# Fill matmuls on TensorE during the routing of both expert layers of an mLSTM and attention trunk

### Which function is being tuned?

```python
def rmsnorm(x, g):
    xf = x.astype(jnp.float32)
    y = xf * lax.rsqrt(jnp.mean(xf * xf, axis=-1, keepdims=True) + EPS)
    return (y * g.astype(jnp.float32)).astype(x.dtype)
...
def hier_moe(h, w_group, b_group, w_router, b_router, w_gate, w_up, w_down):
    """Two-level MoE: top-1 expert group, then top-2 experts inside that group."""
    shp = h.shape
    x = h.reshape(-1, D_MODEL)
    T = x.shape[0]
    f32 = jnp.float32
    gl = (x @ w_group).astype(f32) + b_group.astype(f32)
    top_g = jnp.argmax(gl, axis=-1)
    p_g = jnp.take_along_axis(jax.nn.softmax(gl, axis=-1), top_g[:, None], axis=-1)
    el = ((x @ w_router).astype(f32) + b_router.astype(f32)).reshape(T, N_GROUPS, EXP_PER_GROUP)
    el_g = jnp.take_along_axis(el, top_g[:, None, None], axis=1)[:, 0]
    top_v, top_i = lax.top_k(el_g, TOP_K_IN_GROUP)
    p_e = jax.nn.softmax(top_v, axis=-1) * p_g
    eidx = top_g[:, None] * EXP_PER_GROUP + top_i
    gates = (jax.nn.one_hot(eidx, N_EXPERTS, dtype=f32) * p_e[..., None]).sum(1).astype(x.dtype)
    y = jnp.zeros_like(x)
    for grp in range(N_GROUPS):
        sl = slice(grp * EXP_PER_GROUP, (grp + 1) * EXP_PER_GROUP)
        hg = jnp.einsum('td,edf->tef', x, w_gate[sl])
        hu = jnp.einsum('td,edf->tef', x, w_up[sl])
        act = jax.nn.silu(hg) * hu * gates[:, sl, None]
        y = y + jnp.einsum('tef,efd->td', act, w_down[sl])
    return y.reshape(shp)
...
    for l in range(DEPTH):
        if l < N_A_LAYERS:
            h = h + mlstm_mixer(rmsnorm(h, norm_mix[l]), m_w_in[l], m_b_gate[l], m_g_out[l], m_w_out[l])
        else:
            if l == N_A_LAYERS:
                k_sh, v_sh, F_sh = shared_kv(h, kv_norm, kv_w, kv_b_f, k_norm)
                h = h[:, N_META:]
            j = l - N_A_LAYERS
            h = h + fox_mixer(rmsnorm(h, norm_mix[l]), f_w_q[j], f_q_norm[j], f_w_o[j], k_sh, v_sh, F_sh)
        h = h + hier_moe(rmsnorm(h, norm_ffn[l]), moe_w_group[l], moe_b_group[l], moe_w_router[l],
                         moe_b_router[l], moe_w_gate[l], moe_w_up[l], moe_w_down[l])
    return h
```

### What was edited?

VectorE now signals once the logits have been read out of PSUM bank 3. TensorE gets a helper that issues fp32 matmuls of 128 columns into bank 3, columns 384 to 511, from two constants; nothing reads them. It is called at three places in each expert layer: after the row transposes, once the logits are read (17 matmuls in layer 0, 21 in layer 1); once ScalarE has read the transposed rows, ahead of the row numbers (18); and after the four broadcasts, ahead of the transposes of the first gathered rows (8).

```diff
--- before.py
+++ after.py
@@ -242,7 +242,7 @@
 
         LAYER0 = {"xs_written": 48, "idx_ready": 3, "tx_done": 16, "ktot_ready": 1, "lgT_ready": 1, "lg_tr":
                   1, "rs_ffn": 1, "xr_tr": 6, "gl_sub": 1, "gl_exp": 1, "v_sub": 1, "v_exp": 1, "xr_read":
-                  1, "bc_mm": 4, "bc_ready": 4, "xT_read": 8, "xT_read0": 8, "gu_done": 8, "silu_done": 8,
+                  1, "lg_read": 1, "bc_mm": 4, "bc_ready": 4, "xT_read": 8, "xT_read0": 8, "gu_done": 8, "silu_done": 8,
                   "act_ready": 8, "down_done": 8, "y_read0": 8, "y_read1": 8, "eall_ready": 1, "pos_mm": 1,
                   "sel_ready": 4, "idx_mm": 3, "tok4_ready": 1, "row4_mm": 1, "row4_ready": 1, "at_done": 8,
                   "at_read": 8, "comb_ready": 8, "c_done": 64, "x_in0": 48, "x_in1": 48, "x_in2": 32}
@@ -840,7 +840,8 @@
                 for t, _, _ in tiles:
                     ins = dve.scalar_tensor_tensor(lg[:, t, :], bank[3][:, t * RW:t * RW + NG + NE], rs[:, t:t + 1],
                                                    b_rt[:, l, :], ALU.mult, ALU.add)
-                link(ins)
+                ins.then_inc(sem("lg_read"), 1)
+                dve.wait_ge(*in_layer("lg_read", l, 1))
                 link(dve.tensor_reduce(gmn, gl, AX.X, ALU.max))
                 first_max(og[:, 0:nt, :], gl, gmn)
                 dve.tensor_tensor(t4n, gl, gmn.to_broadcast(bc3), ALU.subtract).then_inc(sem("gl_sub"), 1)
@@ -1323,6 +1324,13 @@
                 for tile in tiles[1:]:
                     stream_rows(*tile)
 
+                def keep_busy(n_):
+
+                    for _ in range(n_):
+                        pe.matmul(bank[3][:, 3 * P:4 * P], ones_f[:, :], ident[:, :], start=True, stop=True)
+
+                pe.wait_ge(*in_layer("lg_read", l, 1))
+                keep_busy(17 if l == 0 else 21)
                 pe.wait_ge(*in_layer("eall_ready", l, 1))
                 for t in [t for t, _, _ in tiles] + [3]:
                     terms = [(q, onesb) for q in range(min(t, nt))]
@@ -1345,6 +1353,7 @@
                     ins.then_inc(sem("idx_mm"), 1)
 
                 pe.wait_ge(*in_layer("xr_read", l, 1))
+                keep_busy(18)
                 rows_of_slots(1, 0, (0, 1))
                 rows_of_slots(2, 1, (2, 3))
                 pe.wait_ge(*in_layer("tok4_ready", l, 1))
@@ -1355,6 +1364,7 @@
                 for r in range(4):
                     pe.matmul(bank[4 + r][:, 0:n], sel4[:, r, :], row4[:, 0:n], start=True, stop=True) \
                         .then_inc(sem("bc_mm"), 1)
+                keep_busy(8)
 
                 def rows_to_cols(b, half):
                     if half == 0:
```

### What did one profiled run look like?

How to read it: one execution, slowest core, us unless ns; L and a number is a source line. 1 busy time by engine, 2 the same in 40 slices (tenths; PEclk the granted TensorE clock), 3 DMA queues, 4 the chain that set the end, 5 groups by cost and what they waited for, 6 DMA issues and landing times.

```text
span 693.2 us, 7668 instructions
## 1 busy us (share of the span) xinstructions
PE 636.0 (92%) x2933; PEld 391.7 (57%) x2933; DVE 205.7 (30%) x602; ACT 143.5 (21%) x396; POOL 30.0 (4%) x56
## 2 busy tenths in 40 slices
PE   6889999999958899999988999999997589999994
PEld 3567877777644444555446777777765334344431
DVE  2233011222045143444444333333312611212311
ACT  1112012322041011111032333333212301111110
POOL 4000000000002000000001000000000300000000
PEclk9999899999985999999999999999999589999998
DMA  9996132213333669999996505131334358999921
GB/s 288 274 276 215 61 126 85 95 61 121 122 125 122 273 282 413 420 423 418 360 348 225 183 1 182 38 147 61 121 122 152 129 210 333 408 422 420 420 113 62
DMA packets 59113, 150.03 MB, mean 216 GB/s; under 512 B 10082, under 2 KB 42914, under 8 KB 46786
## 3 DMA queue, kind: packets, MB, share of 16 engines
q1 hardware_dynamic: 55554, 136.71, 53.4%
q0 software_dynamic: 2912, 10.64, 4.5%
q10 hardware_dynamic: 608, 2.16, 0.8%
HBM read 146.27 MB, written 3.23 MB: 216 GB/s over the span
## 4 chain that ended last, share of the span: by engine, by line
PE 83%; DMA 6%; DVE 5%; ACT 2%; issue 2%; SPq 1%; ACTq 0%; DVEq 0%
PE bank L1169 34%; PE bank L1387 15%; PE bank L1411 7%; DMA ring<-in_moe_w_up 6%; PE bank L1426 3%; PE bank L1430 3%; PE bank L1264 3%; PE bank L1369 2%; PE bank L1178 1%; PE bank L1548 1%; PE bank L1535 1%; PE bank L1356 1%; PE bank L1196 1%; PE bank L1577 1%; PE bank L1300 1%
## 5 line engine op out<-in xcount | busy, mean ns | idle before, releaser
L1169 PE MATMUL bank<-xT,ring 128*128 128x272 f32 x640 | 158.4, 404 | 5.2 <-ACT qk_area L518 3.0
L1169 PEld LDWEIGHTS bank<-xT,ring 128*128 128x128 f32 x640 | 123.6, 196 | 32.9 <-issue 6.4
L1387 PE MATMUL bank<-ring,gate_area 128*64 128x512 f32 x512 | 119.7, 622 | 7.6 <-ACT gate_area L617 2.6
L1387 PEld LDWEIGHTS bank<-ring,gate_area 128*64 128x64 f32 x512 | 39.8, 143 | 81.5 <-issue 81.5
L1169 PE MATMUL bank<-tok,ring 128*128 128x272 f32 (+1 forms) x256 | 61.0, 391 | 0.6 <-DVE tok L1153 0.6
L1411 PE MATMUL bank<-ring,gate_area 128*64 128x512 f32 x256 | 57.9, 593 | 0.0
L1169 PEld LDWEIGHTS bank<-tok,ring 128*128 128x128 f32 x256 | 47.4, 190 | 13.5 <-issue 6.1
L929 DVE TENSOR_TENSOR qk_area<-qk_area,bank 128x256 f32<-128x256 f32 x16 | 6.7, 418 | 114.6 <-ACT qk_area L625 114.6
L1411 PEld LDWEIGHTS bank<-ring,gate_area 128*64 128x64 f32 x256 | 19.5, 137 | 35.3 <-issue 35.3
L451 POOL DMA_INDIRECT qk_area<-xs,idx x16 | 17.9, 1117 | 463.6 <-DVE idx L815 339.4
L1426 PE MATMUL bank<-big 128*128 128x272 f32 x128 | 32.5, 399 | 1.2 <-DVE big L943 1.2
(11 more groups left out here) (243 smaller groups left out, 573.4 us busy)
## 6 DMA issues: line engine op xcount, KB each, us to landing
ring<-in_moe_w_gate SPq DMA_DIRECT2D x32, 1024.0 KB, 12.3
ring<-in_moe_w_up SPq DMA_DIRECT2D x32, 1024.0 KB, 13.7
ring<-in_moe_w_down SPq DMA_DIRECT2D x32, 1024.0 KB, 7.5
ring<-in_m_w_in SPq DMA_DIRECT2D x12, 1024.0 KB, 11.8
ring<-in_kv_w SPq DMA_DIRECT2D x8, 1024.0 KB, 12.0
ring<-in_m_w_out SPq DMA_DIRECT2D x4, 1024.0 KB, 9.0
ring<-in_f_w_q SPq DMA_DIRECT2D x4, 1024.0 KB, 12.5
ring<-in_f_w_o SPq DMA_DIRECT2D x4, 1024.0 KB, 5.2
```

Source lines behind the costliest of these rows:

```text
L1169: ins = pe.matmul(bank[c % 2][:, 0:n], w[:, k, half * P:half * P + P], x[:, k, 0:n], start=(k == 0), stop=(k == KB - 1))
L1387: ins = pe.matmul(bank[1][s, :], xgT[b % 2][:, q, s], ring[:, r:r + 2, q * FE:(q + 1) * FE], start=(q == 0), stop=(q == KB - 1))
```

### How fast was the old version?

| | us |
|---|---|
| median of 3 runs | 693.25 |
| lowest, highest | 692.15, 695.26 |
| the profiled execution's own time | 694.91 |
| span of its trace | 693.2 |
| TensorE busy in the span | 636.0 |

### What happened to the run time?

Slower: a run takes 0.67% more time than it did.

The changed kernel takes 698.64 us (median of 7 runs, 696.95 to 699.22) against 693.35 us for the kernel before (7 runs beside it, 692.15 to 696.30). The ratio is 1.0067, 95% interval 1.0049 to 1.0085: slower, by 3.4 to 5.9 us. The profiled execution took 697.10 us, its span is 695.3 us.

The account below looks back on a forecast made before the run. It took TensorE to be on the chain of waits nearly throughout, slowed to half clock after idling in the routing. Savings of 3.3 us in layer 0 and 1.6 in layer 1 sum to 4.9: 688.5 us predicted, range 684.5 to 693.5.

Parts of the forecast that it names:

- the first two fills hold the clock: Routing of both layers: the fills remove nothing but hold TensorE at 2.4 GHz; layer 0's four broadcasts get 2.0 us shorter.
- The way to the other side: First fill fails to hold the clock, later fills run at half rate: 709 us; slower by over 0.5% given 0.08.
- the price of one fill matmul at full clock: All fills: a 128-column fp32 matmul takes about 0.22 us, estimated from the gate and up group's 7.02 us.
- the third fill at 1.8 us: Behind the broadcasts: the fill of 8 matmuls adds 1.8 us, against broadcasts 2.0 us shorter in layer 0.
- the first gate and up group at full clock: First gate and up group after the routing: saves 2.05 us in layer 0 and 2.9 in layer 1.
- a risk that holds the saving back: Transposes between third fill and gate and up leave TensorE half idle, so the clock may fall there after all.
- the late gather of layer 1: Layer 1 routing: the second fill ends at 544.4, selection ready at 541.7; indices and gather come 2.1 us late.
- forecast 3.3 us won: Layer 0 in total: 0.4 from broadcasts, fill of 8 and the rest, 0.8 transposes, 2.05 gate and up.
- forecast 1.6 won: Layer 1 in total: 0.8 on transposes and 2.9 on gate and up, against the gather 2.1 us late.

### Why was the prediction wrong?

The forecast was 688.5 us, 4.9 us faster; the kernel became 5.3 us slower by the medians (698.64 against 693.35).

**Main cause.** The second and the third fill stand on the path that sets the end, and the full clock that they were to keep is lost again as the long work behind them begins. Counted from the start of the transposes of the logits, the broadcasts started 2.3 us later in layer 1 because of the second fill (in layer 0 only 0.1), and the third fill took 3.61 and 3.27 us in front of the next transposes. The first gate and up group, the long work, won only 0.3 and 1.2 us against that, so that at its end layer 0 was 0.5 us and layer 1 1.9 us late. The second group of layer 0, where the clock now stayed down longer, added 1.56 us. With the first fill alone the kernel took 694.55 us, 1.0018 times the kernel before (1.0002 to 1.0035); with all three 1.0067 times (1.0049 to 1.0085). Taking out only one of the two leaves the loss nearly whole: 1.0058 without the third (1.0039 to 1.0077), 1.0064 without the second (1.0039 to 1.0089); by the medians 3.3 and 4.6 us are left. Those two intervals overlap that of the full change, so the runs do not rank the second and third fill; the traces say what each does.

**Right: the first two fills hold the clock.** The granted clock stayed at 1.00 until about 211.6 us in layer 0, where it had fallen at 203.4 before (16.5 against 6.0 us from the start of the logits' transposes), and the four broadcasts took 2.10 us instead of 3.99. The way to the other side that the forecast named, the first fill failing and 709 us, did not come about.

**Right: the price of one fill matmul at full clock.** The forecast was 0.22 us; the 18 of the second fill took 4.21 us on the chain in layer 0, 0.234 each.

**Wrong: the third fill at 1.8 us.** It took 3.61 us in layer 0 and 3.27 in layer 1, because the clock fell to 1.2 GHz 0.1 us after its start in layer 0 and 0.4 us after it in layer 1. So the broadcasts won 1.9 us in layer 0 and the fill spent 3.6 behind them, a net loss of 1.7, where a net gain of 0.2 us had been counted (2.0 less 1.8). This mis-sized term is 1.8 us in layer 0 and 1.5 in layer 1.

**Wrong: the first gate and up group at full clock.** The sum counted 2.05 us in layer 0 and 2.9 in layer 1. The group took 8.78 us in both, where it had taken 9.08 and 9.96: 0.3 and 1.2 us won. Between the third fill and the group TensorE does two sets of four transposes, 0.45 and 0.71 us in layer 0, and waits 0.8 and 1.3 us; then the clock fell anew at 218.4 us, 0.1 us into the group, and was at 0.50 until 221.8. The prediction named such a fall as a risk that holds the saving back, and gave it no term in the sum. In both traced executions of the changed kernel, in both layers, the clock was down during the first part of that group. Of all traced kernels only one got a first group through at full clock, in layer 0, in 7.09 us: the one with twelve more fill matmuls ahead of the broadcasts, and there they put off the start of the group by 2.2 us.

**Missed: the second gate and up group of layer 0.** The forecast had no term for it. It took 10.06 us instead of 8.50, another 1.56 us. The clock, which before had been at 0.50 from 234.1 to 237.5 us, was at 0.50 from 232.1 to 238.9: 6.0 us of the group instead of 2.9. The group of the kernel before in its chain, then the clock by microsecond, of the kernel before and of the changed one:

```profile
234.60 8.50 PE bank L1387 x32
...
234.00:235.00 1.00, 0.40 (x2) 0.32 (x4) 0.00 (x0) 0.50 (x2) 0.92 (x1) 0.53 1.06 451
237.00:238.00 1.00, 1.00 (x6) 0.42 (x4) 0.00 (x0) 0.00 (x0) 0.00 (x0) 0.76 0.99 418
...
232.00:233.00 1.00, 0.14 (x2) 0.17 (x4) 0.00 (x0) 0.76 (x3) 0.66 (x1) 0.53 1.00 426
238.00:239.00 1.00, 1.00 (x6) 0.40 (x4) 0.00 (x0) 0.00 (x0) 0.00 (x0) 0.55 1.00 422
```

It repeats (10.03 and 10.04 us in two other executions with the same layer 0) and is 8.49 us without the third fill. In every trace of layer 0 in which this group started 37.3 to 37.5 us from the start of the logits' transposes it took 8.5 to 8.6 us; with starts at 37.8 it took 10.0 to 10.1, at 38.3 (twelve more fill matmuls) 9.66, and at 40.0 (without the second fill) 8.71. So its length goes with the time at which the earlier work ends; what places the fall there was not settled. It is no small matter: of the 1.8 us that leaving out the third fill gave in layer 0, 1.6 are this group's. In layer 1 the second group took 7.09 us before and with all three fills, but 8.78 us without the third fill, without the second, and with the second cut to 5 matmuls. Changing the time of work moves the falls of the clock in work that the change doesn't touch.

**Right in size, but not a cost that can be had back: the late gather of layer 1.** The second fill waits for ScalarE there, ran from 540.80 us on for 4.3 us, and the first row numbers came 2.5 us late from the start of the logits' transposes, where 2.1 had been counted. With that fill cut to 5 matmuls the broadcasts started 2.1 us earlier, but at 1.2 GHz (3.76 us instead of 1.99), and the first group started only 0.5 us earlier. In the execution traced, too long a fill delayed the chain and too short a one let the clock fall, and both cost about the same; the kernel took 697.86 us, 1.0066 times the kernel before (1.0040 to 1.0092).

**The sum again.** Layer 0, to the end of its second group: forecast 3.3 us won, measured 2.0 lost. The difference of 5.3 is 1.8 for the third fill, 1.75 for the first group and 1.56 for the second group, with 0.2 left. Layer 1, to the same point: forecast 1.6 won, measured 1.9 lost; the 3.5 us are 1.5 for the third fill, 1.7 for the first group and 0.3 left.

The Trainium skill, "TensorE: Matmul & The Clock Gate", section "What's actually happening", says that the clock gate follows how busy TensorE has been recently. The kernel with twelve more fill matmuls ahead of the broadcasts of each layer agrees: the granted clock stayed at 1.00 until 19.7 us instead of 16.5 from the start of the logits' transposes in layer 0 (the third fill itself began 2.4 us later there), and through the whole third fill in layer 1 (1.98 us), and its mean was 0.975 to 0.984 in nine executions against 0.967 to 0.974.

### What carries over to other kernels?

Keeping the clock of TensorE up is worth only what the work that still runs at the full clock afterwards saves, and a fill must be paid at the clock it will really get: here 8 matmuls cost 3.6 us, not 1.8, in front of a group that ran 3.4 of its 8.78 us at half clock. A fill stays off the path only inside a wait that ends later than it does, so compare its end with the releaser's, in each layer by itself (in layer 1 ScalarE releases the second fill at 540.5 us and the selection is ready at 541.7, which leaves no room for 4.2 us). A higher mean granted clock (0.974 against 0.954) is no gain in itself; read the lengths of the real groups on the chain.

### What did the runs show of the hardware?

The clock fell without TensorE ever being idle for long. Between the first fill (197.2 us) and the fall at 211.6 us in layer 0 of the changed kernel, the longest idle stretch was 0.5 us; what stood ahead of the fall were one-column matmuls, three small transposes and that wait, and then two microseconds of broadcasts with 4 rows. The 2 us stretch with the least work in it (the first busy time is TensorE's, 1.00 the granted clock):

```profile
208.00:210.00 2.00, 1.48 (x12) 0.96 (x11) 1.54 (x7) 0.00 (x0) 1.46 (x1) 1.00 0.00 0
```

The table of the two states in the Trainium skill, "TensorE: Matmul & The Clock Gate", section "What's actually happening", ties the half clock to idling. By the busy time in the records this trace does not agree, and the measurement decides: it was 1.48 of 2 us in the emptiest such stretch. With twelve 128-column matmuls put among the one-column ones the fall came at 217.0 us, 0.8 us behind the broadcasts, though TensorE was busy for all of every 2 us stretch from 204 to 216. So a busy TensorE in the records and a TensorE that keeps its clock are two things.

The clock came back late. In layer 0 of the changed kernel TensorE worked without a gap from 209.4 to 215.6 us, and the granted clock was 0.50 from 211.6 to 215.0 of it. So this fill, which began as the clock fell, was paid at the low clock nearly from end to end (3.61 us).
